# A block with a PEER expert layer on eight cores: from gather 20 on, issue three behind the dot products instead of four behind the landings

### What does this kernel compute?

```python
def peer_ffn(x, ...):                       # x: 256 tokens x 1024; 8 heads, 16 experts each
    top_s, pos = lax.top_k(cand, PEER_TOPK)           # 16 of 256 pairs of keys
    eidx = jnp.take_along_axis(cidx, pos, axis=-1)    # rows of tables of 16384 experts
    g = jax.nn.softmax(top_s, axis=-1)
    u = expert_down[eidx]                             # gathered rows, 1024 floats each
    act = gelu(einsum("chkd,cd->chk", u, xc))
    vv = expert_up[eidx]                              # gathered rows, 1024 floats each
    return einsum("chk,chkd->cd", g * act, vv)
x = x + mixer(rmsnorm(x)); x = x + peer_ffn(rmsnorm(x), ...); return rmsnorm(x, final_norm_g)
```

### What does the change do?

From gather 20 on, GpSimd waits for the dot product of gather g - 3 and no longer for the landing of gather g - 4. The down parts of gathers 30 and 31 wait for dot product 27 (before: the landing of gather 26), the up parts for dot product 28 (before: the landing of gather 27). The semaphore `dot_ready` is there already; VectorE raises it at each dot product.

```diff
 DEPTH, DEPTH_FROM = 4, 12
+PACE, PACE_FROM = 3, 20
...
             for g in range(GATHERS - LATE):
                 if g % EARLY == 0:
                     pool.wait_ge(experts_ready, g // EARLY + 1)
+                if g >= PACE_FROM:
+
+                    pool.wait_ge(dot_ready, g - PACE + 1)
                 wait_home(g)
-                if g >= DEPTH_FROM:
+                if DEPTH_FROM <= g < PACE_FROM:
                     wait_down(pool, g - DEPTH)
...
             for i in range(LATE):
+                pool.wait_ge(dot_ready, GATHERS - LATE - PACE + 1)
                 wait_home(GATHERS - LATE + i)
-                wait_down(pool, GATHERS - LATE - DEPTH)
...
-            wait_down(pool, GATHERS - LATE - DEPTH + 1)
+            pool.wait_ge(dot_ready, GATHERS - LATE - PACE + 2)
```

### Where does the old version spend its time?

One profiled execution on the slowest core, in us unless ns is written; L12 is line 12 of the kernel. 1 busy time (PEld: TensorE's weight loads), 2 busy tenths in 40 slices (PEclk: granted clock), 3 DMA queues, 4 the chain that ended last, 5 costly groups with the idle time before them and its releaser, 6 DMA issues.

```text
span 193.1 us, 2157 instructions; the slowest of 8 cores (190.4 to 193.1 us)
## 1 busy us (share of the span) xinstructions
PE 100.0 (52%) x844; PEld 52.9 (27%) x844; DVE 88.3 (46%) x215; ACT 39.4 (20%) x72; POOL 48.3 (25%) x43
## 2 busy tenths in 40 slices
PE   0049989999997655344227001674034430443852
PEld 0037977874443322112003000121001110111521
DVE  1027797200126500983340889884443535343451
ACT  0154927213232311041005012100000000000031
POOL 1000270400000000287330003533534434347000
PEclk9999999999999999975555555555555555555885
DMA  5999999999999999999999999999999999999940
GB/s 143 260 299 341 322 339 346 329 328 365 326 338 350 339 345 343 322 374 322 317 321 338 334 345 321 329 348 339 343 355 336 346 345 334 343 341 331 268 168 27
DMA packets 9090, 61.11 MB, mean 317 GB/s; under 512 B 1012, under 2 KB 1140, under 8 KB 2168
## 3 DMA queue, kind: packets, MB, share of 16 engines
q0 software_dynamic: 4896, 33.56, 51.2%
q1 hardware_dynamic: 3320, 21.12, 32.7%
q10 hardware_dynamic: 864, 6.31, 10.1%
HBM read 60.85 MB, written 0.13 MB: 316 GB/s over the span
## 4 chain that ended last, share of the span: by engine, by line
DMA 63%; PE 18%; POOL 7%; issue 5%; ACT 3%; DVE 2%; POOLq 1%; another core or an unknown queue 1%; ACTq 0%; DVEq 0%
DMA ring<-in_experts,expert 37%; DMA ring<-in_stream 20%; DMA ring<-in_experts,late_rows 5%; POOL ring L335 5%; PE psum L702 4%; PE psum L783 2%; PE psum L763 2%; PE psum L764 2%; PE psum L765 2%; POOL lo L272 1%; POOL ring L345 1%; ACT hi L370 1%; POOLq L76 1%; ACT squares_keys L379 1%; DVE ring L653 1%
## 5 line engine op out<-in xcount | busy, mean ns | idle before, releaser
L702 PE MATMUL psum<-ring,spread 128*32 128x256 f32 x256 | 30.2, 617 | 59.9 <-DVE spread L660 57.7
L335 POOL DMA_INDIRECT ring<-in_experts,expert x30 | 35.6, 1187 | 96.8 <-PE psum L702 55.7
L653 DVE SCALAR_TENSOR_TENSOR ring<-ring,x_wide 128x1024 f32<-128x1024 f32 x32 | 39.0, 1227 | 36.6 <-DMA ring<-in_experts,expert 35.2
L702 PEld LDWEIGHTS psum<-ring,spread 128*32 128x32 f32 x256 | 9.2, 153 | 79.8 <-DVE spread L660 73.2
L450 ACT ACTIVATE gelu<-dots,stats 128x2 f32<-128x2 f32 (+1 forms) x17 | 5.0, 295 | 79.6 <-DVE ring L653 79.6
L702 PE MATMUL psum<-ring,ffn_T 128*32 128x256 f32 x128 | 10.1, 432 | 11.5 <-DMA ring<-in_stream 11.0
L272 POOL TENSOR_TENSOR lo<-ring,hi 128x1024 fp32r<-128x1024 f32 x3 | 7.2, 2398 | 29.8 <-ACT hi L370 29.8
L717 PE MATMUL psum<-h_T,ring 128*128 128x256 f32 x16 | 5.5, 516 | 12.4 <-DVE h_T L495 12.4
L370 ACT ACTIVATE hi<-ring 128x1024 fp32r<-128x1024 f32 x7 | 7.3, 1053 | 4.4 <-DMA ring<-in_stream 2.5
L522 DVE TENSOR_REDUCE stats<-psum 128x2 f32<-128x512 f32 x1 | 0.7, 692 | 16.2 <-PE psum L804 16.2
L702 PEld LDWEIGHTS psum<-ring,ffn_T 128*32 128x32 f32 x128 | 3.5, 117 | 17.0 <-DMA ring<-in_stream 14.7
(11 more groups left out here) (163 smaller groups left out, 148.3 us busy)
## 6 DMA issues: line engine op xcount, KB each, us to landing
ring<-in_stream SPq DMA_DIRECT2D x18, 1024.0 KB, 21.3
ring<-in_stream ACTq DMA_DIRECT2D x5, 1024.0 KB, 32.0
x_cols<-in_all_T ACTq DMA_DIRECT2D x1, 1038.0 KB, 11.1
squares_keys<-in_keys SPq DMA_DIRECT2D x2, 512.0 KB, 14.1
ring<-in_stream SPq DMA_DIRECT2D x2, 512.0 KB, 19.9
ring<-in_experts,expert POOLq DMA_INDIRECT x30, 11.8
out_x<-x_att SPq DMA_DIRECT2D x1, 128.0 KB, 1.7
ring<-in_experts,late_rows POOLq DMA_INDIRECT x4, 11.4
```

The source lines that it names most:

```text
L335: pool.indirect_dma_start(ring[:, 2 * home(g):2 * home(g) + 2, :].rearrange("p a d -> p (a d)"), None, experts, bass.IndirectOffsetOnAxis( ...
L653: dve.scalar_tensor_tensor(down_of(g), down_of(g), 1.0, x_wide[:, :, :].rearrange("p c n -> p (c n)"), ALU.mult, ALU.mult, accum_out=dots[ ...
L702: done = pe.matmul(target[c * OWN:(c + 1) * OWN, :], left, rows[:, c * QUARTER:(c + 1) * QUARTER], start=start, stop=stop)
```

### How fast was the old version?

| what | value |
|---|---|
| time, median of 3 | 195.19 us |
| the profiled execution | span 193.1 us on core 2; the cores' spans are 190.4 to 193.1 us |
| DMA queue 0 (the gathers) | 33.56 MB of 61.11 MB, 51.2% of the 16 engines' span |
| chain that ended last | DMA 63%, PE 18%, POOL 7% |
| full gathers, issue on POOL (line 335) | 30, mean 1187 ns busy |
| full gathers, issue to landing | median 11.8 us |
| VectorE dot products (line 653) | 32, mean 1227 ns |
| VectorE idle before them | 36.6 us, 35.2 of it ended by the landing of a gather |

### Faster or slower?

The edit cost 1.4% of the run time.

| | before | after |
|---|---|---|
| time, median | 195.12 us (4 runs, 195.05 to 195.20) | 197.80 us (4 runs, 197.69 to 198.19) |
| ratio | | 1.0143, 95% interval 1.0117 to 1.0168 |
| slowest core of the profiled execution | 193.1 us (core 2) | 196.0 us (core 1) |
| full gathers, issue to landing, median of all 30 | 11.8 us | 11.5 us |
| late halves, issue to landing, median | 11.4 us | 7.2 us |

The kernel became 2.68 us slower. These lines are from the page of the kernel after: the span, the two DMA rows of the 40 slices, the chain that ended last, and the groups of gather issues and of dot products.

The account below looks back on a forecast made before the run. The prediction took transfers to bound the stretch where the change acts. From 195.2 us it took 0.7 us for evenness, less 0.3 us for the late halves: 195.2 - 0.4 = 194.8 us, range 193.6 to 197.3.

Parts of the forecast that it names:

- The stretch is bound by transfers: Between 140 and 150 us the 16 DMA engines are busy 0.99 at 345 GB/s; VectorE works 3.96 us of 10.
- Most of a gather's 11.5 us is waiting in the queue, and nothing of the delay has to reach the end: Gather 21, issued 4.1 us later, has 7.3 us to land; about 6 us of transfer is still ahead of it.
- A shorter queue evens out the 16 DMA engines, and that gives 0.7 us: From 183 to 188 us, a quarter to a third of about 2.4 us lost to uneven engines is regained.
- The late halves cost 0.3 us: Last half gather, issued at 182.2 instead of 177.18, keeps 5.4 us to land; 0.3 us deducted for the late halves.
- The way to the other side: Gathers still need 8.0 us: cycle 3.3 instead of 3.05 us, 2.5 us over ten gathers, 197.7 us; chance of slower 0.35.

### Why was the prediction wrong?

**The main cause.** The change leaves too few gathers on the way to keep the transfer rate full: three at a time instead of four. In the stretch where it acts the mean number fell from 3.76 to 2.55 per core, the rate from 341 to 312 GB/s (mean of the cores, 150 to 176 us), and the gathers that follow each other every 3.07 us came every 3.31. From dot product 19 to 29 that is 2.1 us of the 2.68 measured. Applied to the full gathers alone, with the late halves as before, the change made the kernel 1.37 us slower (ratio 1.0073, 1.0042 to 1.0103). The depth alone, three back but still behind the landing, made it 1.17 us slower; the later signal alone, behind the dot product but still four back, cost nothing (ratio 0.9996).

**"The stretch is bound by transfers": right.** VectorE did less in 26 us after the change than before (10.77 instead of 11.58 us on core 1), and the rate fell with the spacing.

**"Most of a gather's 11.5 us is waiting in the queue, and nothing of the delay has to reach the end": this step failed.** That much of it was queue time is true: with no other gather of its core on the way a gather took 5.48 us from issue to dot product (one gather at a time, one run). And with a depth of four, waiting for the dot product instead of the landing cost nothing (ratio 0.9996, 0.9956 to 1.0036): the 0.8 us of delay came off the latency. But the prediction treated the queue as a store that gives time back until the last moment. With three gathers and a gap of 1.57 us between the start of a dot product and the next issue, the full rate wants a latency of 3 x 3.07 - 1.57 = 7.64 us. It was 8.43 us. The missing 0.79 us, over three gathers, is 0.26 us each; 0.24 was measured. This sum only counts the loop and says what failed, not why the latency didn't fall further. Two gathers ahead held about 6 us of transfer on paper, and the rate fell all the same. Even three behind the landing, with 2.9 on the way, gave only 326 GB/s and cost 1.17 us (ratio 1.0069, 1.0027 to 1.0111); with 3.5 on the way, four back, it was the full 341 GB/s.

**"A shorter queue evens out the 16 DMA engines, and that gives 0.7 us": the evening-out came, the time didn't.** The sixteen signals by which a gather reports its landing came within 2.72 us of each other before and within 1.28 us after; for the last half gather the stretch shrank from 2.9 to 1.6 us. But from dot product 29 to 31 the kernel needed 4.2 us before and 4.5 us after, and the stretch ahead of it lost 2.1 us. No gain from the evenness reached the end.

**"The late halves cost 0.3 us": the measurement agrees with it.** With the change made for them alone the kernel took 0.23 us more, although the last was issued 3.4 us later; the interval (ratio 1.0000 to 1.0062) reaches from nothing to 1.2 us.

**The way to the other side.** The prediction priced it: a gather that still needs 8.0 us gives a spacing of 3.3 us and 197.7 us. The latency was 8.43 us, the spacing 3.31 and the time 197.80. So the sum that came true was given as the rival, and the range ended at 197.3. That it hit so closely is in part luck: it took 1.95 us for the gap between a dot product's start and the next issue, where 1.57 was measured (GpSimd started some 0.35 us after the dot product's end, not 0.72), and 8.0 us for the latency, where 8.43 was; the two errors cancel. The case for the rival could have been made stronger, as the 11.5 us of a gather was read as queue plus transfer, without a start: alone, some 2.6 us pass from the issue until its bulk moves (core 4 of the kernel with one gather at a time). With a gap of 1.57 us that is 4.2 us after the start of the dot product that was waited for. By this estimate only 2 us of other gathers' transfers are then in hand, and dot products follow each other 2.5 to 3.9 us apart even at full depth (core 1 of the kernel before, 149 to 180 us).

**What stays open.** Why 2.5 to 2.9 gathers on the way don't suffice when one alone takes 5.48 us (three would allow 7.64) isn't shown. The uneven end of a gather is of the right size. After the change the first of its sixteen signals came 7.08 us after the issue and the last 8.37 us. Had all come with the first, 7.08 + 1.57 = 8.65 us would fit into the 9.21 us of three gathers at the full rate; with the last, it is 9.94. But no run changed the unevenness alone, so this is an estimate, and an unequal share of the memory between cores would fit as well. Also not settled is the size: the two parts of the change (full gathers alone, late halves alone), run apart on a second chip, add up to 1.6 us by their medians, and the whole on the first chip cost 2.68. Their intervals together reach from 1.2 to 2.9 us, so noise may be all of the difference; the whole change wasn't run on the second chip.

### What carries over to other kernels?

Before cutting the number of transfers in flight, work out the latency that the new loop allows at the full rate (number times spacing, less the gap from a landing, which is where the dot product starts, to the next issue), and compare it with the latency at a shallower depth, not with that of the full queue, which stretches to whatever the depth leaves room for. Keep at least one transfer more than this sum asks for: here three fitted on paper, and only four, with 3.5 on the way, gave the full rate. A later signal was free at the ample depth. With one transfer less it went with a spacing of 3.25 instead of 3.16 us in the profiled executions; in the whole time its share wasn't clear of the noise.

### What did the runs show of the hardware?

- **The DMA share doesn't show the loss.** It was 0.99 at 341 GB/s, 0.99 at 326 and 0.98 at 312. It fell only with two on the way (0.81 at 270) and with one (0.42 at 148). The rate in GB/s, not the share, tells whether such a queue is full.
- **A gather alone moves faster than a gather in the crowd.** With one gather per core on the way, its bulk moved at 406 GB/s (2.2 us on core 4), while eight full queues hold 341 GB/s per core. The Trainium skill, HBM Reference, Specifications (TRN2), says that the two cores of a memory domain share its bandwidth, with about 358 GB/s for each when both stream. The 341 GB/s here, somewhat below, agree with that; no run had only one core of a pair at work.
- **The fixed part of a gather is large.** Alone it took 5.48 us from issue to dot product for 1.05 MB, and only 3.4 us of that lay between the first and the last packets (core 4). The Trainium skill, DMA: Bandwidth & Descriptors, Anatomy of one DMA — SWDGE (gpsimd) path, fits a transfer with 2.0 us and 436 GB/s, which as an estimate would be 4.4 us. The measured 5.48 us is longer; it includes the issue itself (0.94 us) and is what counts here.
- **The parts of a gather end together when few are on the way**: within 0.56 us with one per core, 1.28 us with 2.55 and 2.72 us with 3.76.
- **An issue on GpSimd beside a dot product is slow.** On core 1, between 146 and 170 us, it took 0.94 us behind the dot product (all 8), mostly 1.30 us when it began about 0.8 us after the dot product's start (6 of 8), and mostly 1.80 us when it began 0.2 us after it (7 of 8). The Trainium skill, GPSIMD Engine Reference, Key points, says that GpSimd shares its SBUF interfaces with VectorE and contends with instructions that read two inputs from SBUF, as the dot product does; these lengths agree, though no run took the dot product away. With it a wait for the end of the dot product is cheaper than it looks: the issue ended some 2.5 us after the dot product's start, against 2.0 us for one that began beside it.
- **The start after a wait depends on where it stands.** With the wait for a landing as the last one before the issue, four back, GpSimd started 0.79 us after the dot product that the same landing released (mean); with three back and that wait ahead of the one for the home, 0.30 us. Gather 24 has one more wait in front, for expert numbers that are there already: where the new wait stood behind it, it started 0.5 us later than the others, on all eight cores (2.00 instead of 1.50 us after the changed kernel's dot product started). Why wasn't tried.
